# First layer norms folded into the eviction of the transposed rows, with the residual rows finished on GpSimd

**Profile.** How to read it: one execution, slowest core, us unless ns; L and a number is a source line. 1 busy time by engine, 2 the same in 40 slices (tenths; PEclk the granted TensorE clock), 3 DMA queues, 4 the chain that set the end, 5 groups by cost and what they waited for, 6 DMA issues and landing times.

```text
span 1083.6 us, 10070 instructions
## 1 busy us (share of the span) xinstructions
PE 960.0 (89%) x3432; PEld 502.9 (46%) x3432; DVE 416.2 (38%) x680; ACT 234.5 (22%) x559; POOL 295.1 (27%) x344
## 2 busy tenths in 40 slices
PE   4899999799998899999999999967997999999900
PEld 3466465345444444446657544547343444444300
DVE  5599999954622222000004222244321111112156
ACT  2421133234572021010004301130111111111111
POOL 6721033234444131000005312201152221221137
PEclk9899999899999999999999999975998999999965
DMA  9410303202030003032200150053797999999562
GB/s 330 158 40 0 117 1 103 53 20 59 0 115 2 1 1 125 31 108 86 78 0 1 41 251 39 20 212 115 305 409 305 417 420 420 389 411 394 200 237 116
DMA packets 46230, 166.12 MB, mean 153 GB/s; under 512 B 8514, under 2 KB 13890, under 8 KB 33892
## 3 DMA queue, kind: packets, MB, share of 16 engines
q1 hardware_dynamic: 39460, 152.88, 36.6%
q0 software_dynamic: 6720, 12.60, 3.1%
HBM read 157.92 MB, written 18.03 MB: 162 GB/s over the span
## 4 chain that ended last, share of the span: by engine, by line
PE 58%; DVE 3%; POOL 3%; issue 2%; DMA 2%; ACT 0%; POOLq 0%; SPq 0%; DVEq 0%
PE ps L1601 25%; PE ps L1967 8%; PE ps L1996 7%; PE ps L1970 5%; PE ps L1776 2%; PE ps L1676 2%; PE ps L1944 2%; PE ps L1701 2%; PE ps L1899 1%; POOL hres L647 1%; PE ps L1610 1%; PE ps L1864 1%; DMA hT<-h_rows,gidx 1%; POOL lnc L637 1%; POOL slot_table L855 1%
## 5 line engine op out<-in xcount | busy, mean ns | idle before, releaser
L1601 PE MATMUL ps<-hT,ring 128*128 128x512 f32 (+1 forms) x512 | 167.8, 490 | 1.7 <-ACT hT L903 1.0
L1601 PE MATMUL ps<-ring,hT 128*128 128x512 f32 (+1 forms) x384 | 145.6, 540 | 0.9 <-issue 0.9
L1182 DVE SCALAR_TENSOR_TENSOR cat<-early,cpar,cat 128x798 f32<-128x798 f32 x120 | 131.3, 1094 | 3.8
L1601 PEld LDWEIGHTS ps<-hT,ring 128*128 128x128 f32 x512 | 98.1, 192 | 69.2 <-issue 60.1
L1601 PEld LDWEIGHTS ps<-ring,hT 128*128 128x128 f32 x384 | 72.6, 190 | 71.1 <-issue 68.7
L749 POOL TENSOR_SCALAR hT<-hT,rinv 128x512 f32<-128x512 f32 (+1 forms) x48 | 67.8, 1424 | 97.0 <-DVE rinv L1279 97.0
L815 POOL DMA_INDIRECT pair_rows<-hT,sidx x22 | 22.0, 1001 | 181.1 <-DVE hT L1525 180.3
L1253 DVE TENSOR_REDUCE nmax<-ps 128x1 f32<-128x256 f32 x24 | 10.2, 425 | 154.7 <-PE ps L1676 154.7
L756 POOL TENSOR_SCALAR memx<-memx,rinv 128x256 f32<-128x256 f32 x24 | 22.1, 924 | 154.1 <-DVE rinv L1237 154.1
L1515 DVE COPY memx<-ps 128x256 f32<-128x256 f32 x22 | 9.3, 424 | 131.2 <-PE ps L1979 131.2
L1996 PE MATMUL ps<-ring,memx 128*64 128x512 f32 (+1 forms) x144 | 58.7, 601 | 0.7 <-DVE memx L1515 0.7
(11 more groups left out here) (261 smaller groups left out, 1494.7 us busy)
## 6 DMA issues: line engine op xcount, KB each, us to landing
ring<-w_down SPq DMA_DIRECT2D x16, 1024.0 KB, 16.9
early<-w_gate SPq DMA_DIRECT2D x12, 1024.0 KB, 10.5
early<-w_up SPq DMA_DIRECT2D x12, 1024.0 KB, 14.1
ring<-w_gate SPq DMA_DIRECT2D x10, 1024.0 KB, 13.2
ring<-w_up SPq DMA_DIRECT2D x10, 1024.0 KB, 16.3
scr<-w_down SPq DMA_DIRECT2D x8, 1024.0 KB, 15.7
cat<-w_down SPq DMA_DIRECT2D x8, 1024.0 KB, 15.3
scr<-w_gate SPq DMA_DIRECT2D x5, 1024.0 KB, 10.6
```

The source lines that it names most:

```text
L1182: ins = v.scalar_tensor_tensor(out=acc[:, c, :], in0=src, scalar=cpar[:, c, k:k + 1], in1=acc[:, c, :], op0=ALU.mult, op1=ALU.add)
L1601: last = t.matmul(out_of(bank), lhs(k), rhs(k), start=(k == 0), stop=(k == KC - 1))
```

**Old kernel.**

| | before |
|---|---|
| median of 3 runs | 1084.79 us (1084.33 to 1085.68) |
| the profiled execution | 1085.32 us, span 1083.6 us |
| busy in the span | PE 960.0, DVE 416.2, ACT 234.5, POOL 295.1 us |

**Task.**

```python
def _layer_norm(x, g, b):
    mu = jnp.mean(x, -1, keepdims=True)
    var = jnp.mean(jnp.square(x - mu), -1, keepdims=True)
    return (x - mu) * lax.rsqrt(var + LN_EPS) * g + b

h = _layer_norm(x, ln_in_g, ln_in_b)          # the first norms of the rows
m = _layer_norm(mem, ln_mem_g, ln_mem_b)      # and of the memory rows
z = h @ w_in                                  # q, k, v, a, gate
att = _blocked_gqa(q, k, v)                   # after RMS norm and rotary positions of q and k
u = _depthwise_conv(a * sigmoid(gate), conv_w, conv_b)      # 31 taps, 512 channels
u = silu(_layer_norm(u, conv_ln_g, conv_ln_b))
h = _layer_norm(ALPHA * h + concat(att, u) @ w_mix_out, ln1_g, ln1_b)
h = _layer_norm(ALPHA * h + cross_attention(h, m), ln2_g, ln2_b)
h = _layer_norm(ALPHA * h + experts(h), ln3_g, ln3_b)       # 32 experts, top 2 inside the top group
```

**Modification.** For the first norms of the rows and the memory rows (`FOLD`), TensorE transposes the rows as soon as ScalarE has normalised them, without gain and bias. After the transpose a channel is a partition, so gain and bias become a scale and a bias for each partition, applied at the eviction: four instructions of 128 columns for each bank. For the rows ScalarE evicts the first bank and VectorE the second; for the memory rows ScalarE evicts both. The gain and bias arrive as columns (`lncol`, laid out by the host). The residual needs rows with gain and bias, so GpSimd finishes `hres` later (`residual_rows`: one multiply and one add of 128 by 1024 for each tile), three tiles before and three after the last two memory tiles' coefficients; ScalarE waits for all six before it touches q, and VectorE before the first residual. The conv parameters come already transposed from the host, which drops four transposes and an eviction; the broadcast loads of the gain and bias rows leave the head of the queue, and the other loads are reordered. All six tiles of rows go through ScalarE now.

```diff
...
@@ -278,7 +277,7 @@
         gbf = gb[:, :, :].rearrange("p a d -> p (a d)")
         mT = [a.rearrange("p (k t) -> p k t", k=4) for a in (gbf, scr[:, 2 * T:2 * T + 2048])]
         o = 2 * T + 2048
-        mgb = scr[:, o:o + 2 * D].rearrange("p (a d) -> p a d", a=2)
+        xgb = scr[:, o:o + 2 * D].rearrange("p (a d) -> p a d", a=2)
         cos_raw = scr[:, o + 2 * D:o + 2 * D + 128].rearrange("p (i d) -> p i d", i=4)
         sin_raw = scr[:, o + 2 * D + 128:o + 2 * D + 256].rearrange("p (i d) -> p i d", i=4)
         raw = [cat[:, 640 * n:640 * (n + 1)] for n in range(2)] + [scr[:, o + 640 * n:o + 640 * (n + 1)] for n in range(4)]
...
@@ -465,11 +465,20 @@
         LN_2 = [LN_1[-1] + 1 + i for i in range(NT)]
         LN_3 = [LN_2[-1] + 1 + i for i in range(NT)]
-        SHORT = (LN_X[0], LN_X[1], LN_2[-1], LN_3[-1])
-
-        def shared(n):
+        SHORT = (LN_2[-1], LN_3[-1])
+        FOLD = LN_X + LN_M
+
+        def hats(n):
             return n + 1 - len([m for m in SHORT if m <= n])
+
+        def gains(n):
+
+            return hats(n) - len(FOLD)
+
+        def dones(n):
+
+            return n + 1 - len(FOLD)
         @block.sync
@@ -501,25 +510,25 @@
                 sp.dma_start(dst, w.rearrange("(k p) c -> p k c", p=P)).then_inc(slab_in[n % 3], 16)
             sp.dma_start(hres[:, 0, :], x[0:P, :]).then_inc(x_in[0], 16)
-            load_gb(0)
-            for i in range(1, NT):
+            sp.dma_start(hres[:, 1, :], x[P:2 * P, :]).then_inc(x_in[1], 16)
+            sp.dma_start(lncol[:, :, :], ln_cols).then_inc(lncol_in, 16)
+            for n in range(2):
+                sp.dma_start(chunks(ring[:, n, :])[:, :, 0:P],
+                             chunks(w_slabs[n][1], True)[:, :, 0:P]).then_inc(first_in, 16)
+            for i in range(2, NT):
                 sp.dma_start(hres[:, i, :], x[i * P:(i + 1) * P, :]).then_inc(x_in[i], 16)
-                if i == 1:
-                    for n in range(2):
-                        sp.dma_start(chunks(ring[:, n, :])[:, :, 0:P],
-                                     chunks(w_slabs[n][1], True)[:, :, 0:P]).then_inc(first_in, 16)
+            sp.dma_start(cpar[:, :, :], cpar_dram).then_inc(conv_in, 16)
             for n in range(2):
                 sp.dma_start(chunks(ring[:, n, :])[:, :, P:512],
                              chunks(w_slabs[n][1], True)[:, :, P:512]).then_inc(slab_in[n], 16)
             for i in range(2):
                 sp.dma_start(mrow[i], mem[i * P:(i + 1) * P, :]).then_inc(mem_in[i], 16)
-            for j in range(2):
-                sp.dma_start(mgb[:, j, :], bcast(lnp[2 + 6 + j])).then_inc(mgb_in, 16)
-            sp.dma_start(cpar_in[:, :], cpar_dram).then_inc(conv_in, 16)
             sp.dma_start(qkg[:, 0, :], bcast(q_gain)).then_inc(rope_in, 16)
             sp.dma_start(qkg[:, 1, :], bcast(k_gain)).then_inc(rope_in, 16)
             sp.dma_start(cos_raw, rope_cos.rearrange("(i p) d -> p i d", p=P)).then_inc(rope_in, 16)
             sp.dma_start(sin_raw, rope_sin.rearrange("(i p) d -> p i d", p=P)).then_inc(rope_in, 16)
+            for j in range(2):
+                sp.dma_start(xgb[:, j, :], bcast(lnp[j])).then_inc(xgb_in, 16)
             load_slab(2)
             sp.dma_start(wr[:, :, :], w_router).then_inc(small_in, 16)
             sp.dma_start(br, bcast(b_router)).then_inc(small_in, 16)
...
@@ -602,48 +611,48 @@
                     n, r = 2 * i + k, k * T + i * P
                     sp.dma_start(prow[n], pair_dram[r:r + P, :]).then_inc(prow_in[n], 16)
             for i in range(NT):
-                sp.wait_ge(ln_done, LN_3[i] + 1)
+                sp.wait_ge(ln_done, dones(LN_3[i]))
                 sp.dma_start(y[i * P:(i + 1) * P, :], hres[:, i, :]).then_inc(y_out, 16)
             sp.wait_ge(y_out, 16 * NT)
         def ln_rows(n):
+            if n in LN_X:
+                return hres[:, LN_X.index(n), :], None, None
             if n in LN_M:
-                return mrow[LN_M.index(n) % 2], mgb[:, 0, :], mgb[:, 1, :]
+                return mrow[LN_M.index(n) % 2], None, None
             if n in LN_1:
                 return hres[:, LN_1.index(n), :], gb1[:, 0, :], gb1[:, 1, :]
-            for ns in (LN_X, LN_2, LN_3):
+            for ns in (LN_2, LN_3):
                 if n in ns:
                     return hres[:, ns.index(n), :], gb[:, 0, :], gb[:, 1, :]
         def gb_wait(eng, n):
-            if n in LN_M:
-                eng.wait_ge(mgb_in, 32)
-            elif n in LN_1:
+            if n in LN_1:
                 eng.wait_ge(gb1_in, 32)
             else:
-                eng.wait_ge(gb_in, 32 * (1 + [n in ns for ns in (LN_X, LN_2, LN_3)].index(True)))
+                eng.wait_ge(gb_in, 32 * (1 + [n in ns for ns in (LN_2, LN_3)].index(True)))
         def pool_coef(pool, n, link):
             pool.wait_ge(ln_stats, n + 1)
             if n - 2 in SHORT:
-                pool.wait_ge(ln_done, n - 1)
+                pool.wait_ge(ln_done, dones(n - 2))
             elif n >= 2:
-                pool.wait_ge(ln_hat, shared(n - 2))
+                pool.wait_ge(ln_hat, hats(n - 2))
             link(nc.gpsimd.tensor_scalar(lnt[:, :], mv[:, n % 2, 1:2], LN_EPS, None, ALU.add))
             link(nc.gpsimd.tensor_tensor(lnc[:, n % 2, 0:1], lnt[:, :], mhalf[:, 0:1], ALU.pow))
             nc.gpsimd.tensor_scalar(lnc[:, n % 2, 1:2], mv[:, n % 2, 0:1], lnc[:, n % 2, 0:1], -1.0,
                                     ALU.mult, ALU.mult).then_inc(ln_coef, 1)
         def pool_gain(pool, n):
-            if n in SHORT:
+            if n in SHORT or n in FOLD:
                 return
             rows, g, _ = ln_rows(n)
             gb_wait(pool, n)
-            pool.wait_ge(ln_hat, shared(n))
+            pool.wait_ge(ln_hat, hats(n))
             nc.gpsimd.tensor_tensor(rows, rows, g, ALU.mult).then_inc(ln_gain, 1)
         def act_hat(act, n):
...
@@ -716,6 +725,15 @@
                 for n in ns[len(ns) - lag:]:
                     pool_gain(pool, n)
+            def residual_rows(tiles):
+
+                pool.wait_ge(xgb_in, 32)
+                for i in tiles:
+                    full(pool, ("hT", 0, i, 0))
+                    full(pool, ("hT", 0, i, 1))
+                    link(g.tensor_tensor(hres[:, i, :], hres[:, i, :], xgb[:, 0, :], ALU.mult))
+                    g.tensor_tensor(hres[:, i, :], hres[:, i, :], xgb[:, 1, :], ALU.add).then_inc(resid_done, 1)
+
             norms(LN_X)
             norms(LN_M[0:2])
@@ -727,7 +745,9 @@
                 link(g.tensor_scalar(tabx[:, 1, :, 0:HD:2], tabx[:, 1, :, 0:HD:2], -1.0, None, ALU.mult))
             pool.sem_inc(tabs_ready, 1)
+            residual_rows(range(0, NT // 2))
             norms(LN_M[2:MT])
+            residual_rows(range(NT // 2, NT))
             def factors(i):
@@ -902,12 +922,27 @@
                     dst = (catv if layer == 2 else hTv)[:, 4 * j:4 * j + 4, i * P:(i + 1) * P]
                     a.activation(dst, bank.rearrange("p (k t) -> p k t", k=4), ACT.Copy).then_inc(free(key), 1)
+            def first_T(i):
+
+                key = ("hT", 0, i, 0)
+                bank = full(act, key)
+                act.wait_ge(lncol_in, 16)
+                for k in range(4):
+                    last = a.activation(hTv[:, k, i * P:(i + 1) * P], bank[:, k * P:(k + 1) * P], ACT.Identity,
+                                        bias=lncol[:, 1, k:k + 1], scale=lncol[:, 0, k:k + 1])
+                last.then_inc(free(key), 1)
+
             def mem_T(i):
+
+                act.wait_ge(lncol_in, 16)
                 for j in range(2):
                     key = ("mT", i, j)
                     bank = full(act, key)
-                    a.activation(mT[j][:, :, i * P:(i + 1) * P], bank.rearrange("p (k t) -> p k t", k=4),
-                                 ACT.Copy).then_inc(free(key), 1)
+                    for k in range(4):
+                        c = 4 * j + k
+                        last = a.activation(mT[j][:, k, i * P:(i + 1) * P], bank[:, k * P:(k + 1) * P], ACT.Identity,
+                                            bias=lncol[:, 3, c:c + 1], scale=lncol[:, 2, c:c + 1])
+                    last.then_inc(free(key), 1)
             def gate(c, s):
@@ -920,16 +955,15 @@
                     act.wait_ge(u_ready, c - 1)
                 a.activation(sig[:, c % 2, t0:t0 + length], bank[:, 0:length], ACT.Sigmoid).then_inc(free(("g", c, s)), 1)
-            rows_T(0, 0)
-            rows_T(0, 1)
+            act_hat(act, LN_X[0])
+            act_hat(act, LN_X[1])
+            first_T(0)
+            first_T(1)
             for n in LN_X[2:]:
                 act_hat(act, n)
             gate(0, 0)
             for i in range(2, NT):
-                rows_T(0, i)
-            bank = full(act, "cpar")
-            a.activation(cpar[:, :, :], bank[:, 0:CC * (TAPS + 3)].rearrange("p (c n) -> p c n", c=CC),
-                         ACT.Copy).then_inc(free("cpar"), 1)
+                first_T(i)
```

(69 more changed lines are left out.)

**Outcome.** Change in run time: +0.85%.

| | before | after |
|---|---|---|
| median | 1085.17 us (4 runs) | 1094.22 us (1093.08 to 1095.52, 4 runs) |
| profiled execution | 1085.32 us, span 1083.6 us | 1093.08 us, span 1091.4 us |
| ratio to before | | 1.0085, 95% interval 1.0067 to 1.0102 |

The change makes the kernel 9 us slower, where 3 us faster was forecast. The page after shows what moved in total: VectorE's (DVE) 120 conv instructions and the span.

What follows compares the result with a forecast made beforehand. VectorE's chain to its first row maximum at 196.27 us was taken as the bound: -7.0 earlier start, -2.4 memory biases, +7.5 collisions, -1.5 vanished collisions, about -3.4; 0.4 taken back, 1081.8 us, range 1075.5 to 1087.5.

Steps and rivals of the forecast that it cites:

- TensorE would start its projections earlier, and VectorE its convolution with it, by 7 us: Opening: first projections near 14.5 instead of 19.41 us, second group near 33 instead of 40.1, first conv 7 us earlier.
- VectorE's chain, and not TensorE's, would carry the change to the end: From the first conv to the first row maximum at 196.27 us: the shift of VectorE's chain there is the gain at the end.
- GpSimd's operations would cost the convolution 7.5 us: Convolution: in 29.5 us of collisions VectorE does about 20 instructions instead of 27, +7.5 us.
- Those two collisions: Two memory gains on GpSimd that collided with the conv before are gone after the change, -1.5 us.
- The count of ten collisions: Some ten of the twelve GpSimd operations of 1024 columns should collide with VectorE's conv, over 29.5 us.
- the 2.4 us of memory biases: Two memory biases, 2.35 us, leave VectorE's chain before its first row maximum, -2.4 us.
- the head start of 7: VectorE's chain to the first row maximum starts earlier because TensorE's opening ends sooner, -7.0 us.
- the strongest way to the other side: Collisions cost VectorE some 13 us, while late tiles or evictions cut the head start to 5 us: about 1089 us.

**Why the prediction was wrong.**

The main cause of the slowdown: of the twelve 128 by 1024 GpSimd operations that finish the residual rows, ten run beside VectorE's convolution, and each makes a VectorE instruction last longer, by 1.9 us on average. From the second gated product to the second conv block VectorE took 56.5 us with them and 37.4 us without them, and the kernel took 1094.2 us with them, 1078.1 us without them, against 1085.2 us before the change. Added to the kernel before, twelve such operations alone cost 21.8 us.

**That TensorE would start its projections earlier, and VectorE its convolution with it, by 7 us: right in kind, too large.** Without gain and bias in the way, the first projections moved from 19.41 to 16.64 us (14.5 was forecast) and the second group of projections, for the 512 tokens, from 40.14 to 35.62: 4.5 us. What ate the rest can be read from the trace. ScalarE's eviction of a bank became four instructions, 1.50 us where one copy took 0.60, and VectorE's takes 1.32 to 1.37 us. So TensorE waited 0.83 us for a bank between tiles 0 and 1, and 1.61 us between the last transpose of tile 1 and the first projection: the profile names ScalarE, but its eviction had ended at 15.67 and VectorE's ended at 16.54. Tiles 2 to 5 followed each other every 2.31 us, though their transposes take TensorE only 1.07. VectorE's wait of 3.56 us for the load of tile 2, ahead of its first eviction, cost little: TensorE ended the transposes of tile 0 at 12.21, and that eviction began at 12.54.

Then the lead shrank once more. TensorE had been busy for only 2.13 us between 28 and 32 and for 1.07 between 32 and 35.6, and the second group began at a granted clock of 0.50 from 35.6 to 38, which is the lower level, 1.2 GHz (stretches of the trace after: length, TensorE's busy time and count, weight loads, VectorE, ScalarE, GpSimd, granted clock, DMA share, GB/s):

```profile
28.00:32.00 4.00, 2.13 (x16) 1.71 (x16) 2.11 (x7) 2.38 (x7) 0.00 (x0) 1.00 1.04 390
32.00:35.60 3.60, 1.07 (x8) 0.87 (x9) 2.65 (x9) 2.36 (x7) 0.00 (x0) 0.96 0.89 316
35.60:38.00 2.40, 2.38 (x3) 1.16 (x4) 2.37 (x5) 0.00 (x0) 0.82 (x3) 0.50 0.03 7
```

Its first 64 matmuls took 22.41 us instead of 20.88. So VectorE got its second gated product 3.0 us earlier and not 7. The kernel before had its own low clock, 0.50 between 33 and 37 us, but that fell on the short transposes.

**That VectorE's chain, and not TensorE's, would carry the change to the end: right.** VectorE's first row maximum of self-attention went from 196.27 to 206.25 us, 10.0 us, and TensorE's transpose of the first probabilities, which waits for it, from 201.56 to 211.54, 10.0 us as well; the time went up by 9. With the twelve operations added to the kernel before, the row maximum moved by 22.4 and the time by 21.8.

**That GpSimd's operations would cost the convolution 7.5 us: the step that failed; they cost 19.1.** The forecast took a conv instruction beside GpSimd to last 1.46 us, from a row that gives 2.92 us busy for "x2" in a window of 2.96 us. In such a row busy time is cut off at the edges of the window, while an instruction that crosses an edge is counted whole. That window, 78.94 to 81.90 us, held the last 0.6 us of a conv instruction of 1.05 us and the first 2.3 us of one of 3.02. The durations of the single instructions say it outright (groups by shape, before, line L1182, from 79 to 85 us: min, median, max):

```profile
L1182 DVE SCALAR_TENSOR_TENSOR cat<-early,cpar,cat x3: 1051/3016/3025, 78.5 to 82.7; 128x798 f32<-128x798 f32 x3
```

A conv instruction lasts 3.02 us there, as long as one GpSimd operation of 2.95 us. The two alternate: VectorE gets one instruction through for each operation of GpSimd. In the change six VectorE instructions in a row, from 82.06 to 99.72 us, stood beside six operations of GpSimd, from 82.12 to 98.87. The timeline of before had shown the price: six conv instructions took 10.37 us, 3.9 more than the 6.43 that they took when nothing ran on GpSimd, so each of the two memory gains beside them cost 1.95 us. Those two collisions vanish with the change, and the forecast gave them 1.5 us instead of 3.9, by the same reading. The count of ten collisions was right: ten VectorE instructions were slowed. With 1.95 instead of 0.75 us for each, ten are 19.5 us, less 3.9. With the 2.4 us of memory biases that left VectorE and the head start of 7, too large as it is, the sum comes out at about -7.0 - 2.4 + 15.6 = +6 us; with the measured 3.0 it is +10. The runs gave the same price: VectorE's stretch grew by 23.4 us when twelve such operations were added to the kernel before, 1.95 for each, and shrank by 19.1 when the change's own were left out, 1.9 for each of the ten.

**That the strongest way to the other side was costlier collisions with a smaller head start: right, but priced at 13 us and 5 us, for a time of 1089.** The collisions cost 19.1 us and the head start was 3.0, so the time came out 5 us above that case too.

**What would have been won.** With the same twelve operations moved behind the convolution the kernel took 1082.1 us, 0.28% under before. So the fold is a small gain, and it was the place of the work that it left over that lost more. That VectorE, doing that work itself, needs only 14.4 us for it (1090.3 us) shows that GpSimd was no help there at all.

The Trainium skill, page "SBUF — State Buffer", section "Who interferes with whom", says that "A DVE instruction with two SBUF inputs contends with a GpSimd instruction that reads SBUF", and that `tensor_scalar` can contend as well, in a mode that takes both ports. This case's traces agree: the conv instruction, which reads the window and the accumulator, lasted 3.02 us instead of 1.05, and the first tap, a tensor_scalar with one SBUF input, 2.61 us instead of 0.69.

**What to carry to other kernels.**

Work moved to GpSimd isn't free where VectorE runs instructions with two SBUF inputs beside it: here an operation that takes GpSimd 2.35 us by itself cost VectorE 1.9 us, more than the 1.2 us in which VectorE does the same itself. Look for a stretch in which VectorE waits or reads the PSUM, and put it there. Take the cost of a collision from the durations of single instructions or from their spacing in the timeline, not from busy time divided by a count in a window of a few instructions.

**What the runs showed of the hardware that was not expected.**

- VectorE and GpSimd don't share the time evenly but take turns by whole instructions: conv instructions of 1.05 us lasted 3.02 us beside GpSimd operations of 2.95 us, while those operations grew only from 2.35 to about 2.98 us. So the engine with the shorter instructions loses more.
- Even gated products of 256 and 512 columns, 1.02 us for two, took 5.32 us beside two GpSimd operations, 2.15 us lost for each, where a conv instruction of 798 columns lost 1.97: here the loss went by the number of collisions, not by the size of the VectorE instruction.
- TensorE's wait for VectorE cost it twice. Behind the wait of 9.30 us the granted clock was 0.50 from 207 to 213 us: the four score matmuls took 1.67 us and the next eight matmuls of 512 columns 4.78 us, where with the twelve operations left out, and a granted clock of 1.00, they took 0.70 and 3.60 us.
- Eight matmuls of 512 columns at 188.62 us took 5.40 us in the change, with a granted clock of 0.76 from 188 to 195 us, and 5.40 us before the change as well, but 3.70 us, at a clock of 1.00, with the twelve operations left out, 1.7 us less. TensorE had waited only about 1 us at a time ahead of them in all three. What let the clock fall there was not tried and stays open.
